# Moving the transposes of the hidden activations two weight units later inside a mixture-of-experts block

## The edit

Inside gate product j (j from 1 on) the four transposes of block j-1 are issued after the third unit instead of after the first. ScalarE's `expert_hi` and VectorE's `expert_lo` stand two units later in their engines' orders as well. Nothing is added or removed.

```diff
@@ ScalarE, expert
-                    if j < NJ and q == 1 and j:
+                    if j < NJ and q == 3 and j:
                         expert_hi(rnd, e, j - 1)
                     if j < NJ and q == 3:
                         c = NJ * (NE * rnd) + j
@@ VectorE, expert
-                    if 0 < j < NJ and q == 2:
+                    if 0 < j < NJ and q == 4:
                         expert_lo(rnd, e, j - 1)
@@ TensorE, expert
                             ins.then_inc(unit_used, 1)
-                            if b == 0 and q == 0 and j:
+                            if b == 0 and q == 2 and j:
                                 turn_hidden(j - 1)
```

## The program it belongs to

```python
D_MODEL, SEQ, N_EXPERTS, TOP_K, D_FF_EXPERT = 1024, 256, 8, 2, 3584

def swiglu(x, wg, wu, wd):
    return (jax.nn.silu(x @ wg) * (x @ wu)) @ wd

def moe_swiglu(x, router, wg, wu, wd):
    ...
    for e in range(N_EXPERTS):
        out = out + combine[:, e:e + 1] * swiglu(t, wg[e], wu[e], wd[e])
    return out.reshape(b, s, d)
```

## Baseline

| | |
|---|---|
| median of 3 runs | 1736.48 us (1735.68 to 1739.07) |
| the profiled execution's own time | 1736.46 us |
| its span | 1734.7 us |
| TensorE matmul busy | 1676.8 us (97%) |
| VectorE busy | 1426.9 us (82%) |
| ScalarE busy | 1175.8 us (68%) |
| chain that ended last | PE 81%, DVE 8%, ACT 5%, issue 4%, DMA 1% |

### Its profile

How to read it: one execution, slowest core, us unless ns; L and a number is a source line. 1 busy time by engine, 2 the same in 40 slices (tenths; PEclk the granted TensorE clock), 3 DMA queues, 4 the chain that set the end, 5 groups by cost and what they waited for, 6 DMA issues and landing times.

```text
span 1734.7 us, 28581 instructions
## 1 busy us (share of the span) xinstructions
PE 1676.8 (97%) x9458; PEld 1455.0 (84%) x9458; DVE 1426.9 (82%) x1706; ACT 1175.8 (68%) x1481; POOL 139.7 (8%) x121
## 2 busy tenths in 40 slices
PE   7899999999989999999999999999999999999997
PEld 7889989999888998788788788788788788788785
DVE  6998766555699876898898997997997998998996
ACT  4676545444466654687786886886887887887784
POOL 1544000000053400000000000000000000000001
PEclk9999999999999999999999999999999999999998
DMA  9754656666565455598998998998998998998992
GB/s 295 199 176 146 200 154 191 185 183 189 143 151 171 146 172 183 191 377 331 337 382 325 339 376 334 337 370 312 361 376 308 361 376 306 367 375 304 370 375 104
DMA packets 316796, 471.68 MB, mean 272 GB/s; under 512 B 14688, under 2 KB 162176, under 8 KB 316688
## 3 DMA queue, kind: packets, MB, share of 16 engines
q1 hardware_dynamic: 314752, 464.58, 78.1%
q0 software_dynamic: 1936, 5.86, 1.4%
HBM read 468.94 MB, written 1.44 MB: 271 GB/s over the span
## 4 chain that ended last, share of the span: by engine, by line
PE 81%; DVE 8%; ACT 5%; issue 4%; DMA 1%; SPq 0%; ACTq 0%; DVEq 0%
PE bank L1116 25%; PE bank L1118 25%; PE bank L1117 25%; ACT whi L378 4%; DVE wlo L639 2%; DVE cacc L748 2%; PE bank L1368 2%; PE bank L1342 1%; DMA raw<-in_w_in_dram 1%; PE bank L1225 1%; PE bank L1245 0%; SPq L263 0%; DVE h L957 0%; PE bank L1213 0%; DVE root L670 0%
## 5 line engine op out<-in xcount | busy, mean ns | idle before, releaser
L639 DVE TENSOR_TENSOR wlo<-raw,whi 128x1024 fp32r<-128x1024 f32 x882 | 1063.5, 1228 | 188.1 <-ACT whi L378 169.4
L378 ACT ACTIVATE whi<-raw 128x1024 fp32r<-128x1024 f32 x882 | 917.4, 1058 | 287.7 <-PE bank L1118 272.8
L1116 PE MATMUL bank<-whi,br_ab 128*128 128x512 f32 x968 | 381.5, 394 | 0.0
L1118 PE MATMUL bank<-whi,br_ab 128*128 128x512 f32 x968 | 377.2, 390 | 0.0
L1117 PE MATMUL bank<-wlo,br_ab 128*128 128x512 f32 x968 | 376.6, 389 | 0.0
L1116 PE MATMUL bank<-x_hi,whi 128*128 128x256 f32 x1056 | 303.0, 287 | 8.3 <-ACT stat L426 4.8
L1117 PE MATMUL bank<-x_lo,whi 128*128 128x256 f32 x1056 | 299.7, 284 | 0.0
L1118 PE MATMUL bank<-x_hi,wlo 128*128 128x256 f32 x1056 | 299.5, 284 | 0.0
L1118 PEld LDWEIGHTS bank<-whi,br_ab 128*128 128x128 f32 x968 | 181.7, 188 | 38.5
L1116 PEld LDWEIGHTS bank<-x_hi,whi 128*128 128x128 f32 x1056 | 203.6, 193 | 11.9 <-issue 9.1
L1117 PEld LDWEIGHTS bank<-wlo,br_ab 128*128 128x128 f32 x968 | 182.0, 188 | 36.3
(11 more groups left out here) (211 smaller groups left out, 1452.1 us busy)
## 6 DMA issues: line engine op xcount, KB each, us to landing
raw<-in_moe_w_gate_dram SPq DMA_DIRECT2D x224, 512.0 KB, 5.4
raw<-in_moe_w_up_dram SPq DMA_DIRECT2D x224, 512.0 KB, 5.7
raw<-in_moe_w_down_dram SPq DMA_DIRECT2D x224, 512.0 KB, 5.1
raw<-in_w_in_dram SPq DMA_DIRECT2D x104, 512.0 KB, 4.0
raw<-in_ffn_w_gate_dram SPq DMA_DIRECT2D x22, 512.0 KB, 4.1
raw<-in_ffn_w_up_dram SPq DMA_DIRECT2D x22, 512.0 KB, 3.9
raw<-in_ffn_w_down_dram SPq DMA_DIRECT2D x22, 512.0 KB, 3.8
raw<-in_w_out_dram SPq DMA_DIRECT2D x16, 512.0 KB, 4.2
```

Of the source, the lines that this page charges most:

```text
L378: act.activation(whi[:, u % SPLIT, :], raw[:, u % RAW, :], ACT.Copy).then_inc(hi_made, 1)
L639: dve.tensor_tensor(wlo[:, u % SPLIT, :], raw[:, u % RAW, :], whi[:, u % SPLIT, :], ALU.subtract).then_inc(lo_made, 1)
L1116: pe.matmul(out_ap, a[0], b[0], start=first, stop=False)
L1118: return pe.matmul(out_ap, a[1], b[0], start=False, stop=last)
```

## On the chip

New time over old: 0.9956, so close to no change.

The kernel with the transposes two units later takes 1729.52 us (median of 5 runs, 1727.37 to 1730.86), against 1736.48 us before (median of 5 runs as well, 1735.68 to 1739.07): ratio 0.9956, 95% interval 0.9944 to 0.9968, so 7.0 us or 0.4% faster.

A forecast was written before the change was run, and what follows sets the result against it. The prediction took TensorE to bound the expert blocks, with a wait for e_h in block 1. Removing it frees 8 x 0.9 = 7 us (0.4%) from 1736.48 us, giving 1729.5 us, range 1727.0 to 1733.0 us.

The forecast's parts named there:

- Two gate units of work put ahead of the transposes fill the wait, and it doesn't come back in another place: Block 1 of each expert: 2.7 us of work independent of e_h exceeds the 0.76 us wait; TensorE shouldn't run into VectorE instead.
- VectorE's lateness is what makes the wait: Block 1: VectorE, still busy with weight remainders when up 0 ends, makes e_h late; TensorE idles 0.76 us.
- In blocks 2 to 6 the transposes cost the same wherever they stand: Blocks 2 to 6: the turn of e_h costs only its own 0.44 us, so moving it changes nothing there.
- All of it lies on the path that ends last: All experts: the whole 7 us shows, since VectorE and ScalarE wait for TensorE again at each expert's end.
- The eighth expert is like the seven seen: Block 1 of the expert ahead of the 800 to 1700 us stretch: taken to wait like the 7 seen, 5.3 us in all.
- The size of one wait: Block 1, last product before the turn to first after: about 1.56 us against 0.67 us in block 2, freeing 0.9 us per expert.
- The way to a slower kernel, ScalarE and VectorE late with their work and TensorE short of split weights: At 48 displaced turns, 0.25 us waits each lose 12 us less the 7: about 1741 us; slower by over 0.2% 0.05.

## Looking back

### Why the prediction was right, and by how much one term was off

The main cause of the 7 us is one wait per expert. An expert is worked in 7 blocks, 0 to 6; in each TensorE makes a gate product and an up product, VectorE makes the hidden activations `e_h` from them, and TensorE transposes `e_h` inside the gate product of the next block. In blocks 2 to 6 a down product stands between the up product and the gate product and gives VectorE time. In block 1 there is none, only short products that spread the expert before over the tokens. There TensorE reached the transposes before VectorE had made `e_h`, because VectorE had two weight remainders (2.35 us together) to make first. (Weights come in as units; a remainder is what is left of a unit when ScalarE has rounded it.) TensorE stood 0.76 us by the profile, 8 times, 6.0 us in all. An addition to `h` (0.74 us) stands ahead of these remainders; how much of the lateness is due to it no run shows. With the transposes moved in block 1 alone the kernel took 1729.3 us; with them moved everywhere but in block 1 it took 1736.7 us, against 1736.4 us for the kernel before beside them.

- **Two gate units of work put ahead of the transposes fill the wait, and it doesn't come back in another place: right.** After the change the transposes have no wait, and TensorE's other waits in the experts are unchanged (3.9 us for remainders, 8.1 us for the additions to `h`, against 3.9 and 8.0).
- **VectorE's lateness is what makes the wait: right.** With VectorE making `e_h` one remainder earlier in block 0, and the transposes left behind the first unit of the gate product, the kernel took 1728.6 us.
- **In blocks 2 to 6 the transposes cost the same wherever they stand: right.** With only these 40 places moved, the experts took 999.59 us, against 999.56 us before.
- **All of it lies on the path that ends last: right.** The experts' stretch, first gate product to last transposes, fell from 999.56 to 991.67 us. In seven of the eight experts ScalarE and VectorE wait for TensorE at the end, so what TensorE gains in block 1 is not given back there: ScalarE's wait before the rounding of the last block's `e_h` stays at up to 6.3 us.
- **The eighth expert is like the seven seen: right.** From 700 us on the kernel before has 8 such waits, 6.0 us.
- **The size of one wait: 0.9 us was forecast, 0.98 us is measured.** The forecast subtracted 0.67 us, from the chain, from 1.56 us, from the timeline. The two views place the same instructions differently: for block 2, where the chain gives 0.67 us, the timeline of the kernel before gives 1250.66 - 1250.08 = 0.58 us. That is also the figure in block 1 after the change, and 1.56 - 0.58 = 0.98 us, times 8 = 7.8 us, beside 7.89 us in the chains. The forecast of 7 us for the whole met the change of medians, 7.0 us, though the experts gave 7.9 us; the 0.9 us between the two is less than the spread of either kernel's runs (3.4 and 3.5 us). That the forecast and the median agree to the tenth of a us is luck.
- **The way to a slower kernel, ScalarE and VectorE late with their work and TensorE short of split weights: not so.** After the change VectorE waited 53.3 us for ScalarE's roundings instead of 42.7, and TensorE's wait for remainders stayed at 3.9 us. With the transposes alone moved, and the rounding and remainder of `e_h` left early in their engines' orders, ScalarE stood still for the transposes 144.2 us, and the kernel still took 1730.0 us. The weights split five units ahead cover it, up to one wait of 0.2 us in that run.

The idle time in a row is smaller than the cost. A product's row lasts 0.39 us while the next starts after 0.23 us, so 0.76 us of idle time counted from the row's end is 0.92 us from the point at which the next would have started; 8 x 0.76 = 6 us understates the gain. The page "Perfetto Trace Analysis" of the Trainium skill, section "Tensor Engine Instruction (MATMUL, LD_WEIGHTS)", says that the profiler estimates the end time of a TensorE instruction from its size instead of observing it. By that, starts are what should be subtracted, and the trace agrees: 0.98 us from starts, 0.99 us per expert in the chains, 0.76 us from the row's end.

The other 0.06 us lies behind the transposes' start: 0.41 us to the next product with the wait, 0.35 us without. In the run without a wait the weight loads of the transposes start at 1232.94 us, together with the last product, 0.23 us ahead of the first transpose; with the wait they start at 1233.18 us and the first transpose at 1233.19 us. The page "TensorE: Matmul & The Clock Gate" of the Trainium skill, section "Architectural detail: the array is 16× 32×32, not 1× 128×128", says that TensorE can pull weight loads ahead of matmuls in flight; the trace agrees, 0.23 us ahead where the data is there. That this makes up the 0.06 us is the likely reading; no run took it apart.

### What to carry to other kernels

In a loop whose passes look alike, look at the first pass by itself: here the long product that hid a handover in blocks 2 to 6 was missing in block 1, and that single place held all of the 0.4%. Such a wait can be filled with independent work on the waiting engine, or removed by putting the late result ahead of less urgent work on the engine that makes it; one of them is enough, and here both gave the same time within the spread of the runs (1729.5 and 1728.6 us). To size a wait, subtract the starts of the same two instructions with and without it, both from the same view.

### What the runs showed that was not expected

- With the transposes alone moved, ScalarE's idle time mostly changed its place. From 700 us on its waits for transposes were 144.2 us where the full change has 44.0 us, while its waits ahead of weight roundings were 78.1 instead of 141.1 us, and of those ahead of the silu, 16.2 us, none is listed: 21 us more in all, not 100.
- Two profiled executions can differ by 3.3 us in code that is the same in every kernel here, where the change is worth 7.9 us. The six profiles reached the first gate product of the experts between 709.3 and 712.6 us. The stretch behind it was 999.56 and 999.59 us with the wait, and 991.65 to 991.83 us in the four profiles without it in block 1. So the stretch sizes the change more finely than the whole span does.
